# Twelve extra transposes at the start, two scalings moved back to VectorE, and three steps reordered in the first stage of a hybrid decoder trunk

### Which function is being tuned?

```python
h = rms_norm(x, even_mix_norm[j])
proj = jnp.einsum('bld,de->ble', h, even_in_proj[j])          # 1024 -> 512 (u) + 4 x 512
u = proj[..., :S5_WIDTH]
hq, hf, hi, hg = jnp.split(proj[..., S5_WIDTH:], 4, axis=-1)
a_out = s5_mixer(u, ...)      # state inputs B u, a complex scan over time, readout Re(C x) + D u, gelu, gate
b_out = hgrn2_mixer(hq, hf, hi, hg, lower_bounds[layer], hgrn_o_norm[j])
mix = jnp.einsum('blc,cd->bld', jnp.concatenate([a_out, b_out], axis=-1), even_out_proj[j])
```

### What was edited?

Four edits. TensorE makes twelve transposes of the identity matrix into PSUM bank 7, whose result nobody reads, before it turns tile 0. The scaling of tiles 2 and 3 by their inverse root mean square goes from ScalarE to VectorE, where `normed` of a tile and `scaled` of the tile before it alternate. ScalarE copies projection 0 out after the sine tables instead of before. On TensorE `proj(1)` comes after `inputs(0)` instead of before it, and `make_taps()` ahead of `proj(3)` instead of behind it.

```diff
--- before.py
+++ after.py
@@ -275,7 +275,7 @@
         slot_full = [sem(f"slot_full{i}") for i in range(RING)]
         slot_free = sem("slot_free")
         consts_set = sem("consts_set")
-        std_done, rstd_done, xs_done = sem("std_done"), sem("rstd_done"), sem("xs_done")
+        std_done, xs_done = sem("std_done"), sem("xs_done")
         turned_psum, hT_done = sem("turned_psum"), sem("hT_done")
         turns_done, trig_done, coefs_done, bT_psum, bT_done = (sem("turns_done"), sem("trig_done"), sem("coefs_done"),
                                                                sem("bT_psum"), sem("bT_done"))
@@ -651,10 +651,6 @@
                     else:
                         act.wait_ge(x_in[tt], 16)
                     deviation(occ, tt, xs[:, tt, :])
-                if occ == 0:
-                    for tt in (2, 3):
-                        act.wait_ge(rstd_done, tt - 1)
-                        act.activation(xs[:, tt, :], x[:, tt, :], ACT.Copy, scale=rstd[:, tt:tt + 1]).then_inc(xs_done, 1)
 
             def expert_hi(layer, m):
 
@@ -712,24 +708,23 @@
                 act.activation(uT[:, cb, :].rearrange("p (s c) -> p s c", c=NSTEP),
                                PS[:, 2 + cb % 2, :].rearrange("p (c s) -> p s c", s=STEP), ACT.Copy).then_inc(u_done, 1)
 
-            def projected(i):
-
-                act.wait_ge(proj_psum, i + 1)
-                dst = (fT, qT0, v_tm, g_tm)[i // 4][:, i % 4, :]
-                act.activation(dst, PS[:, 7 if i >= 12 else 6 + i % 2, :], ACT.Silu if i // 4 in (1, 3) else ACT.Copy)\
-                    .then_inc(proj_done, 1)
-
             for n in range(2 * STEP):
                 act.wait_ge(bT_psum, n + 1)
                 act.activation(inT[:, n // 2, n % 2, :, :], PS[:, (0, 1, 4, 5)[n % 4], :].rearrange("p (a b) -> p a b", b=128),
                                ACT.Copy).then_inc(bT_done, 1)
 
-            projected(0)
             act.wait_ge(coefs_done, PHASE)
             act.activation(nsinT, cosT, ACT.Sin, scale=TWO_PI)
             act.activation(cosT, cosT, ACT.Abs)
             act.drain()
             act.activation(cosT, cosT, ACT.Sin, scale=-TWO_PI, bias=half_pi).then_inc(trig_done, 1)
+
+            def projected(i):
+
+                act.wait_ge(proj_psum, i + 1)
+                dst = (fT, qT0, v_tm, g_tm)[i // 4][:, i % 4, :]
+                act.activation(dst, PS[:, 7 if i >= 12 else 6 + i % 2, :], ACT.Silu if i // 4 in (1, 3) else ACT.Copy)\
+                    .then_inc(proj_done, 1)
 
             def exponentials(h):
                 act.wait_ge(hg_sub, 2 * h + 2)
@@ -755,7 +750,7 @@
                 act.wait_ge(glu_psum, b + 1)
                 act.activation(uT[:, b, :], PS[:, (0, 1, 4, 5)[b], :], ACT.Sigmoid).then_inc(glu_sig, 1)
 
-            for i in range(1, 10):
+            for i in range(10):
                 projected(i)
                 if i == 4:
                     act.drain()
@@ -987,7 +982,7 @@
 
             def inverse(occ, tt):
                 dve.wait_ge(std_done, TT * occ + tt + 1)
-                return V.reciprocal(rstd[:, tt:tt + 1], std[:, tt:tt + 1])
+                V.reciprocal(rstd[:, tt:tt + 1], std[:, tt:tt + 1])
 
             def normed(occ, tt):
 
@@ -1004,13 +999,11 @@
                         .then_inc(hT_done, 1)
 
             dve.wait_ge(param_in, 16)
-            normed(0, 0)
-            normed(0, 1)
-            inverse(0, 2).then_inc(rstd_done, 1)
-            scaled(0, 0)
-            inverse(0, 3).then_inc(rstd_done, 1)
-            for tt in range(1, TT):
-                scaled(0, tt)
+            for tt in range(TT + 1):
+                if tt < TT:
+                    normed(0, tt)
+                if tt >= 1:
+                    scaled(0, tt - 1)
             def weights_lo(layer, s):
 
                 dve.wait_ge(w_hi_done, HELD * layer + s + 1)
@@ -1737,6 +1730,8 @@
                     ins.then_inc(turned_psum, 1)
 
             pe.wait_ge(const_in, 16)
+            for n in range(12):
+                T(PS[:, 7, 0:128], ident, ident)
             for tt in range(TT):
                 turn_tile(0, tt)
             pe.wait_ge(hT_done, 2 * TT)
@@ -1837,13 +1832,13 @@
 
             proj(0)
             turn_inputs()
-            proj(1)
             pe.wait_ge(u_done, 4)
             pe.wait_ge(bT_done, 2 * STEP)
             inputs(0)
+            proj(1)
             proj(2)
+            make_taps()
             proj(3)
-            make_taps()
             proj(4)
             inputs(1)
             proj(5)
```

More of the change, by code:

```diff
@@ L713, in _ @@
                                PS[:, 2 + cb % 2, :].rearrange("p (c s) -> p s c", s=STEP), ACT.Copy).then_inc(u_done, 1)
+            for n in range(2 * STEP):
+                act.wait_ge(bT_psum, n + 1)
+                act.activation(inT[:, n // 2, n % 2, :, :], PS[:, (0, 1, 4, 5)[n % 4], :].rearrange("p (a b) -> p a b", b=128),
+                               ACT.Copy).then_inc(bT_done, 1)
+            act.wait_ge(coefs_done, PHASE)
+            act.activation(nsinT, cosT, ACT.Sin, scale=TWO_PI)
+            act.activation(cosT, cosT, ACT.Abs)
+            act.drain()
+            act.activation(cosT, cosT, ACT.Sin, scale=-TWO_PI, bias=half_pi).then_inc(trig_done, 1)
             def projected(i):
```

### Where does the old version spend its time?

How to read it: one execution, slowest core, us unless ns; L and a number is a source line. 1 busy time by engine, 2 the same in 40 slices (tenths; PEclk the granted TensorE clock), 3 DMA queues, 4 the chain that set the end, 5 groups by cost and what they waited for, 6 DMA issues and landing times.

```text
span 849.9 us, 11097 instructions
## 1 busy us (share of the span) xinstructions
PE 792.9 (93%) x4236; PEld 555.9 (65%) x4236; DVE 602.3 (71%) x821; ACT 467.3 (55%) x633; POOL 171.6 (20%) x169
## 2 busy tenths in 40 slices
PE   5999999999999899999998999999899899999992
PEld 3455545555688778777876554656579788777871
DVE  4699974766554789887887366756745798787880
ACT  5042202814333388787874127776635488786781
POOL 5400001400001233333310000133101223323211
PEclk9999999999999899999999999999999899999997
DMA  9322020204552599989887100042063599999951
GB/s 371 142 95 68 34 100 1 99 1 149 210 211 100 201 416 335 327 318 324 308 285 268 62 0 1 24 175 100 0 271 145 225 393 344 315 322 323 325 155 30
DMA packets 31451, 160.94 MB, mean 189 GB/s; under 512 B 7601, under 2 KB 7729, under 8 KB 16032
## 3 DMA queue, kind: packets, MB, share of 16 engines
q1 hardware_dynamic: 18432, 130.03, 40.3%
q0 software_dynamic: 11232, 24.60, 10.1%
q10 hardware_dynamic: 1728, 5.52, 1.8%
HBM read 152.32 MB, written 24.12 MB: 208 GB/s over the span
## 4 chain that ended last, share of the span: by engine, by line
PE 59%; DMA 15%; DVE 13%; ACT 7%; issue 2%; POOL 2%; DVEq 1%; ACTq 0%; SPq 0%; POOLq 0%
DMA ring<-stream 14%; PE PS L1784 11%; PE PS L1971 9%; PE PS L2100 8%; PE PS L2211 8%; DVE w_lo L980 6%; PE PS L2124 3%; PE PS L1750 3%; ACT w_hi L673 3%; PE PS L2246 2%; PE PS L1916 2%; PE PS L2259 2%; PE PS L2269 1%; DVE left_hi L980 1%; DVE arena L986 1%
## 5 line engine op out<-in xcount | busy, mean ns | idle before, releaser
L980 DVE TENSOR_TENSOR w_lo<-ring,w_hi 128x2048 fp32r<-128x2048 f32 x92 | 209.6, 2289 | 42.4 <-ACT w_hi L673 35.9
L2100 PE MATMUL PS<-w_hi,left_hi 128*128 128x512 f32 x512 | 176.8, 407 | 8.3 <-DVE left_hi L980 8.0
L673 ACT ACTIVATE w_hi<-ring 128x2048 fp32r<-128x2048 f32 x86 | 164.3, 1915 | 34.8 <-DMA ring<-stream 30.8
L2100 PEld LDWEIGHTS PS<-w_hi,left_hi 128*128 128x128 f32 x512 | 97.8, 191 | 31.0 <-DVE left_hi L980 11.6
L2100 PE MATMUL PS<-w_lo,left_hi 128*128 128x512 f32 x256 | 101.4, 396 | 0.0
L2124 PE MATMUL PS<-w_hi,left_lo 128*128 128x512 f32 x256 | 84.8, 392 | 3.7 <-DVE left_lo L980 2.4
L2211 PE MATMUL PS<-ring,hT 128*128 128x512 f32 (+1 forms) x192 | 74.9, 537 | 0.9 <-DVE hT L980 0.9
L524 POOL DMA_INDIRECT arena<-rows x32 | 50.5, 1577 | 66.4 <-PE PS L2077 54.4
L2124 PEld LDWEIGHTS PS<-w_hi,left_lo 128*128 128x128 f32 x256 | 48.0, 188 | 15.8 <-issue 3.2
L1784 PE MATMUL PS<-ring,hT 128*128 128x512 f32 x128 | 57.6, 599 | 0.4 <-ACT arena L719 0.4
L1784 PE MATMUL PS<-hT,ring 128*128 128x512 f32 x128 | 56.3, 596 | 0.0
(11 more groups left out here) (274 smaller groups left out, 1364.2 us busy)
## 6 DMA issues: line engine op xcount, KB each, us to landing
ring<-stream SPq DMA_DIRECT2D x110, 1024.0 KB, 17.2
arena<-stream SPq DMA_DIRECT2D x6, 1024.0 KB, 8.4
rows<-arena POOLq DMA_DIRECT2D x8, 512.0 KB, 3.1
x<-stream SPq DMA_DIRECT2D x4, 1024.0 KB, 6.3
x<-x_in SPq DMA_DIRECT2D x4, 512.0 KB, 5.3
x<-x_in ACTq DMA_DIRECT2D x4, 512.0 KB, 4.3
sums<-x POOLq DMA_DIRECT2D x4, 512.0 KB, 3.8
x<-sums SPq DMA_DIRECT2D x4, 512.0 KB, 5.1
```

What stands on the lines that cost most here:

```text
L673: act.activation(w_hi[pair], held_slot(layer, m), ACT.Copy).then_inc(w_hi_done, 1)
L980: return V.tensor_tensor(out, a, b, op)
L2100: ins = mm(PS[:, 2, :], a, b, start=k == 0 and t == 0, stop=k == KD - 1 and t == 2)
```

### What were the times without the change?

| what | value |
|---|---|
| time, median of 3 runs | 853.03 us (851.54 to 855.2) |
| profiled execution, its own time | 851.54 us |
| its span | 849.9 us |
| busy in the span | PE 93%, DVE 71%, ACT 55%, POOL 20% |
| PE busy from 100 to 140 us | 40.00 us |
| granted TensorE clock in every stretch up to 140 us | 1.00 |
| identity matrix (64 KB, issued at 1.31 us), time to landing | 5.0 us |
| last VectorE step of the readout coefficients | 72.89 us, takes 2.29 us |

### What did the forecast say?

The prediction took TensorE to bound the kernel up to about 157 us. It added +2.0 us for the opening and +1.0 for the reordering, +3.0 on 853.0, giving 856.0 us, range 853.0 to 859.0.

### Did it help?

The edit cost 0.67% of the run time.

The changed kernel took 857.64 us (median of 6 runs) against 853.11 us for the kernel before, a ratio of 1.0067 with a 95% interval of 1.0038 to 1.0098. Timed again on another occasion, against 31 runs of the kernel before, it took 857.30 us (12 runs) against 853.82 us: 1.0033, interval 1.0014 to 1.0052. The change makes the kernel slower, by about 3 to 6 us (2.8 with an interval of 1.2 to 4.4 in the larger comparison, 5.7 with 3.2 to 8.4 in the smaller). The ratios are those of the comparison as a whole and not quotients of the two medians, which lie 3.5 us apart in the larger and 4.5 in the smaller.

The account below looks back on a forecast made before the run.

Parts of the forecast that it names:

- That the other engines mostly wait for TensorE: Up to about 157 us: TensorE bounds the kernel, busy without a gap from 16.91 us, while ScalarE and VectorE mostly wait.
- That the delay passes to the end: Later stages: a delay of TensorE before the first projection, or a bubble inside, should reach the end whole.
- The wait ahead of the state inputs, 1.0 us: After the input transposes end at 55.0 us: TensorE stands still until ScalarE's copies end at 56.0, +1.0 us.
- The opening, +2.0 us: Before the first projection: added transposes delay about 1.0 us, VectorE scaling another 1; projection starts near 18.9 us, +2.0.
- the added ones warm nothing: Start of the opening: granted clock is 1.00 already, so the twelve transposes bring no speed and cost 2.9 us.
- Moving the scaling of two tiles to VectorE: Opening, tiles 2 and 3: VectorE needs 2.4 us per tile against TensorE's 1.96, adding up to another 1 us.
- The copy of projection 0 and the taps, both called free: Copy waits until 66.8 us, needed near 69; taps come up near 76, coefficients ready at 75.2: no cost for either.

### Why the prediction of +3.0 us came out right, with an opening that was wrong

The forecast was 856.0 us, +3.0, and the kernel measured +2.8 us (interval 1.2 to 4.4) in the larger comparison and +5.7 (3.2 to 8.4) in the first. The size was right, and by luck: of the terms in the sum only the smaller one was near, and it is not what the total is made of.

**The main cause.** In the new order TensorE has to wait for other engines at three places of a stretch in which it never waited before. The limit is set by the readout taps: they were moved ahead of the fourth projection and need coefficients that VectorE has ready at about 75.5 us. VectorE in turn has waited for GpSimd until 27.5 us; TensorE's projections have no part in that, and with TensorE put off by 2.8 us behind the turned tiles the coefficients were still ready at 75.6. From there TensorE still has 1.9 us of taps and 13.9 us of two projections ahead of the second half of the state inputs, so this starts at 91.3 us instead of 88.5: 2.9 us, and the offset is still 2.87 us in the stage at 238 us. With the order alone changed and the old opening kept, it started at 91.37 us, and the kernel took 3.2 us longer (1.3 to 5.3). With only the taps moved, TensorE stood still for 3.51 us ahead of them and started them at 75.76. The 2.9 us are measured against one trace of before whose opening was late; four other traces with the old opening reach the first projection, or what was put ahead of it, 0.1 to 0.7 us earlier, so against these the offset is up to 3.6 us.

**That the other engines mostly wait for TensorE: wrong for VectorE.** In the kernel before, VectorE was busy for 9.3 to 9.9 us of every 10 from 30 to 100 us. TensorE was never held up, so it bounded the stage, but VectorE was only a little behind, and work of TensorE that is moved forward meets it.

**That the delay passes to the end: right.** The forecast held that later stages take nothing back. With 25 transposes whose result nobody reads ahead of the first projection and nothing else changed, the kernel took 4.4 us longer (2.2 to 6.7).

**The wait ahead of the state inputs, 1.0 us: right as a wait, not as a term of the sum.** The trace has 1.15 us until ScalarE has copied the last of the turned coefficients. But a wait in front of a later, longer one does not add to it: with the taps moved alone, and this wait away, they started no earlier (75.76 against 75.53 us).

**The opening, +2.0 us: the step that failed.** The forecast took 0.243 us for every transpose and concluded that the added ones warm nothing, because the profile grants the full clock from the start. In the trace of the change the transposes of tiles 2 and 3 took 1.16 us for eight instead of 1.94, and the first projection began 0.35 us late, not 2.0. Whether the added ones brought this about is not shown: with only the scaling moved the two tiles took 1.16 us each as well. The granted clock in the records was 1.00 throughout, also while transposes took 421 ns each instead of 273, so at the start of an execution it does not show that TensorE is at its full pace; in a trace where it had fallen to 0.50, transposes took 418 ns. The page "TensorE: Matmul & The Clock Gate" of the Trainium skill (section "Part 1: The HAM clock gate (the "warmup" mystery)") says that throttled is the state at rest and that activity releases it; by the durations of the transposes this trace agrees, by its granted clock it does not. Moving the scaling of two tiles to VectorE, which the forecast charged with one microsecond, cost nothing by itself: alone it gave 0.9997 of the time (0.9970 to 1.0025). What it does cost was not in the forecast: in the four traces that have it, GpSimd was 0.3 to 1.0 us slower over its first tables, and VectorE's coefficients were ready at 75.5 to 76.7 us, against 75.2 to 75.7 in the six others. Only the new order makes TensorE wait for them.

**What the forecast did not see in the opening.** In two of three traces with the whole opening the granted clock then fell to 0.50 near the start of the first projection, for over 3 and for over 6 us; ahead of the fall TensorE had stood idle for about 0.8 to 0.9 us before each of the last pieces. The third trace had such gaps too (0.61, 0.93 and 0.85 us), and so had the one with the scaling moved alone (0.41, 0.93 and 0.85), and there it did not fall: what decides is not known. In none of seven traces of kernels without this pair of edits did it fall in the opening. With the opening changed alone the kernel took 3.2 us longer (1.2 to 5.0), and in its trace the second half of the state inputs was 3.6 us late. So the opening alone costs as much as the order alone. The two do not add up: in one series the kernel took 857.20 us with the opening changed, 857.04 with the order changed and 857.30 with both, so that taking back either of the two gains nothing that these runs can tell. The reason is the wait for the coefficients, which takes up a late opening: in the second trace of the change the fall cost 1.7 us in the first projection, and TensorE still waited 0.23 us ahead of the taps. That trace was 0.87 us later than the first only because GpSimd and VectorE had the coefficients ready 0.87 us later.

**The copy of projection 0 and the taps, both called free: wrong by a little.** Both judgements counted on an opening 2 us late. As TensorE arrived earlier, it waited 0.19 us for the copy and 0.78 us for the taps' coefficients. This is how the sum came out right: the time that the forecast gave to the opening was instead waited in front of the coefficients, whose time VectorE sets. Nothing ties the two sizes together; that they match is chance.

**What stays open.** The size is known only to a few microseconds: the two comparisons gave 2.8 and 5.7 us, and 18 further executions of the changed kernel, timed without the kernel before beside them, have a median of 859.8 us. How often the clock falls in the opening was not counted, since each kernel has one trace, or two. That VectorE's scaling of a tile is what holds GpSimd up rests on the times at which the slow steps fell, not on an experiment. The twelve transposes alone took 2.3 us longer (0.2 to 4.4) in runs of which the one trace shows no fall, so whether they can cause it without the VectorE scaling, or what else cost that time, isn't known. The medians of the single edits, 2.3 to 3.5 us, overlap in their intervals; the sizes given here for the parts of the order rest on the traces.

### What carries over to other kernels?

When work is moved forward on the engine that bounds a stage, ask when each of its inputs is ready by the other engines' own clocks; the latest of these sets a floor, and the waits in front of it do not add to it. A sum of delays should therefore be made as a timeline with its readiness times, and not by adding the terms. Where two edits hide behind the same wait, undoing one of them shows nothing; try each of them alone on the kernel before. And a busy engine should not be handed throwaway work on the strength of an assumed warm-up: look at the durations of its first instructions and at the granted clock after its gaps.

### What did the runs show of the hardware beyond what was expected?

- Transposes of 128 x 128 took 421 ns each at the start of an execution and 273 ns later, while the granted clock in the records was 1.00 for both; where it had fallen to 0.50 they took 418 ns. Such a duration is the better sign of TensorE's pace there.
- After 3.51 us without work the granted clock was 0.51 from 76 to 78 us and 0.50 until past 79, and 64 small matmuls took 3.43 instead of 1.96 us. The change's own gaps, 1.15, 0.19 and 0.78 us with work between them, left it at 1.00. The page "TensorE: Matmul & The Clock Gate" of the Trainium skill (section "HAM oscillation — how this bites in real kernels") describes a matmul kernel in which a wait for data makes TensorE go on at the lower rate; this trace agrees.
- In the four traces with VectorE scaling tiles 2 and 3, the small steps of GpSimd (128 x 16) that overlapped one of these scalings took 0.47 to 0.79 us, the same ones elsewhere 0.20 to 0.26. With two more such scalings on VectorE, the first GpSimd tables took 22.6 to 23.1 us instead of 22.1 to 22.3.
- The late stages differ from execution to execution: from the start of the second half of the state inputs to the end the ten traces have 761.4 to 768.6 us, with falls of the granted clock at different places. A single pair of traces gave 5.6 us where the cause was worth 2.9.
